# Column modulation, layer 1's weights and rows prepared in layer 0's FFN, w_out kept in SBUF, and a new order of VectorE's steps in a two-layer encoder kernel

### What does this kernel compute?

```python
mod = silu(c) @ w_ada[l] + b_ada[l]                 # six vectors of 1024: sh1, sc1, g1, sh2, sc2, g2
h = rmsnorm(x, norm_mix[l]) * (1 + sc1) + sh1
z = h @ w_in[l]                                     # 1024 -> 2560: q, k, v of A and C, u of B
oa = rmsnorm(dilated_mixture_attention(...), norm_a_out[l])   # A: 6 heads, three dilations
ob = multiscale_pool(ub, w_pool[l], pool_scale[l])            # B: 256 columns
oc = rmsnorm(neighbourhood_attention(...), norm_c_out[l])     # C: 6 heads, 2-D windows
x = x + g1 * (concat([oa, ob, oc]) @ w_out[l])
h2 = rmsnorm(x, norm_ffn[l]) * (1 + sc2) + sh2
gate, up = split(h2 @ w_ffn_in[l])                  # 1024 -> 2 x 2816
x = x + g2 * ((silu(gate) * up) @ w_ffn_out[l])
# after layer 1, the last: rmsnorm(x, norm_final)
```

### What does the change do?

- The normalised rows are only scaled by their root (one tensor_scalar to bf16); modulation is applied after the transpose, where a column of the model is a partition: eight tensor_scalar per tile of 512 tokens, in place in hT and hT3, with the vectors as per-partition scalars. No vector is broadcast for the norms any more; only g1 and g2 still go by way of DRAM.
- In layer 0's FFN stage each finished tile's rows are also normalised for layer 1 (h1_row), transposed (turn "h1") and stored (ht_scr). Layer 1 begins by loading them into hT, and makes no rows, squares or transposes.
- Layer 1's six modulation vectors (48 pieces of w_ada), and the cast of its w_ffn_in, move from the first stages to layer 0's FFN stage, and its first w_in tiles are loaded at that stage's end. The cast has runs of 256 columns in place of 128 and half the DMAs.
- The scaled w_out is written straight into the SBUF tile in which the FFN stage reads it, in the last head pair's steps. The tiles of x, the mixers' output and the first FFN weights are loaded for the FFN stage before the first stage ends.
- Tokens are in natural order in the FFN stage; the strided access is in the product of A, where it was in that of C. The pooling alternates its two channel blocks.
- In a step, the product that normalises a block comes ahead of evictions and background work.

```diff
-    pieces = [(0, 2), (0, 3), (0, 4), (0, 5), (1, 0), (1, 1)] if l == 0 else [(1, 2), (1, 3), (1, 4), (1, 5)]
+    pieces = [(0, 2), (0, 3), (0, 4), (0, 5)] if l == 0 else []
...
-    for k, s in enumerate(spread(8, PAIR_AT[3] + 14, PAIR_AT[4])):
+    for k, s in enumerate(spread(8, PAIR_AT[5] + 3, PAIR_AT[6] - 4)):
...
-    wi_scr = dscr("wi_scr", [2, NJ, 128, 2 * 8 * 128], BF16)
-    wout_scr = dscr("wout_scr", [2, D_, D_], BF16)
+    wi_scr = dscr("wi_scr", [2, NJ // 2, 128, 8 * 2 * 256], BF16)
+    ht_scr = dscr("ht_scr", [8, 128, S_], BF16)
...
+        def load_wi(n):
+            if n >= 3:
+                e.wait_ge(s_fi, 2 * (l * 88 + n - 2))
+            else:
+                e.wait_ge(s_wic, 16 * 16 * (l + 1))
+            e.dma_start(out=wis[n % 3][:, :, :, :], in_=wi_scr[l, n % 11].rearrange("p (k g c) -> p k g c", g=2, k=8)).then_inc(s_wi[n % 3], 16)
...
+        def load_x3(tt):
+            if tt >= 3:
+                e.wait_ge(s_x3o[tt % 3], 64 * (x3_count(l, tt) - 1))
+                if l == 0:
+                    e.wait_ge(s_h2, ROW_NO[(0, "h1", tt - 3, 3)] + 1)
+            if tt == 2:
+                e.wait_ge(s_wop, 22 * (l + 1))
+            e.dma_start(out=xt3s[tt % 3][:, :, :], in_=tile_rows(x_in if l == 0 else xs1, tt)).then_inc(s_x3[tt % 3], 16)
...
             if l == 0:
-                bg_loads(7)
                 for n in range(4):
                     load_x(n)
                 bg_loads(15)
-                store_mod(0, 0)
                 for n in range(4, NX):
                     load_x(n)
-                store_mod(0, 1)
+                for n in range(NX, 32 + 4 + NX):
+                    if n < 32:
+                        load_x(n)
+                    if 4 + NX <= n:
+                        store_rows((l, "TA", n - 4 - NX), 0, n - 4 - NX)
             else:
-                for n in range(NX):
-                    load_x(n)
-            e.wait_ge(s_mst, 16 * (2 if l == 0 else 8))
-            e.dma_start(out=sh1b[:, :], in_=mods_scr[l, 0].partition_broadcast(128)).then_inc(s_ab, 16)
-            e.dma_start(out=A1b[:, :], in_=mods_scr[l, 1].partition_broadcast(128)).then_inc(s_ab, 16)
-            for n in range(NX, 32 + 4 + NX):
-                if n < 32:
-                    load_x(n)
-                if 4 + NX <= n:
-                    store_rows((l, "TA", n - 4 - NX), 0, n - 4 - NX)
+                for tt in range(8):
+                    e.dma_start(out=hT[:, :, tt * 512:(tt + 1) * 512], in_=ht_scr[:, :, tt * 512:(tt + 1) * 512].rearrange("c p n -> p c n")).then_inc(s_hl[tt], 16)
+                for n in range(32):
+                    store_rows((l, "TA", n), 0, n)
 
             def load_v14(G):
                 p, g = divmod(G, 4)
...
+                if s == PAIR_AT[5] + 3:
+                    e.wait_ge(s_un, UT[(l, "QK", 5, 1, 7)]["n"] + 1)
+                    load_x3(0)
+                    load_x3(1)
+                if s == PAIR_AT[5] + 24:
+                    e.wait_ge(s_mo[0], 16 * (12 * l + 11))
+                    e.wait_ge(s_mo[1], 16 * (12 * l + 10))
+                    for i in range(2):
+                        e.wait_ge(s_po[i], 16 * (4 * l + 1))
+                    load_mix(0)
+                if s == PAIR_AT[5] + 30:
+                    load_wi(0)
...
+                    if l == 0 and 1 <= tt <= 6 and j + 2 in ADA_J:
+                        load_ada(tt, ADA_J[j + 2])
+                    if l == 0 and tt in (3, 6) and j == 21:
+                        store_mod(1, tt - 1)
+                    if l == 0 and tt > 0 and j == 10:
+                        e.wait_ge(s_hT3, ROW_NO[(0, "h1", tt - 1, 3)] + 1)
+                        e.dma_start(out=ht_scr[:, :, (tt - 1) * 512:tt * 512].rearrange("c p n -> p c n"), in_=hTn[:, :, :]).then_inc(s_hts, 16)
...
+                for n in range(4):
+                    turn0(n)
                 unit(("AD", 0, 0))
                 unit(("AD", 0, 1))
-            for n in range(4):
-                turn0(n)
+                for n in range(4, 8):
+                    turn0(n)
             for tt in range(8):
                 unit(("QK", 0, 0, tt))
                 unit(("QK", 0, 1, tt))
                 for s in range(4):
                     unit(("TA", 4 * tt + s))
-                    if tt < 7:
-                        turn0(4 * tt + 4 + s)
+                    if l == 0 and tt < 6:
+                        turn0(4 * tt + 8 + s)
 
...
+            def ada_sum(tt):
+                e.wait_ge(s_fD, 8 * tt)
+                e.wait_ge(s_hT3, ROW_NO[(0, "h1", tt - 1, 3)] + 1)
+                for c in range(8):
+                    mm = e.matmul(pb[7][:, 2 * c:2 * c + 2], lhsT=accf[:, c * 128:(c + 1) * 128], rhs=onesf[:, 0:2], start=True, stop=True, skip_group_check=True)
+                mm.then_inc(s_adf, 1)
...
+                    if l == 0 and tt > 0 and 6 <= j <= 9:
+                        turn("h1", tt - 1, j - 6)
+                    if l == 0 and 1 <= tt <= 6 and j == 18:
+                        ada_sum(tt)
...
+            def next_root(tt):
+                if tt > 0:
+                    e.wait_ge(s_h2, ROW_NO[(0, "h1", tt - 1, 3)] + 1)
+                e.wait_ge(s_sqf, 4 * (tt + 1))
+                e.activation(out=rsf[:, :], in_=ssqf[:, :], func=AF.Ln, scale=1.0 / D_, bias=epsc[:, 0:1]).then_inc(s_lf, 1)
+                e.wait_ge(s_lf, tt + 1)
+                e.activation(out=rsf[:, :], in_=rsf[:, :], func=AF.Exp, scale=-0.5).then_inc(s_rsf, 1)
...
-                    if k > 0 or l > 0:
-                        e.wait_ge(s_wos, 16 * (8 * l + k))
+                    if k == 0:
+                        e.wait_ge(s_un, UT[(l, "QK", 5, 1, 7)]["n"] + 1)
                     if k in (3, 4):
-                        e.tensor_tensor(out=obuf[:, :], in0=stg[i % 3][:, :], in1=g1b[:, :], op=ALU.mult).then_inc(s_bgD, 1)
+                        op = e.tensor_tensor(out=wout_sb[:, k, :], in0=stg[i % 3][:, :], in1=g1b[:, :], op=ALU.mult)
                     else:
-                        e.scalar_tensor_tensor(out=obuf[:, :], in0=stg[i % 3][:, :], scalar=cols[:, cb0 + 64 + k:cb0 + 65 + k], in1=g1b[:, :],
-                                               op0=ALU.mult, op1=ALU.mult).then_inc(s_bgD, 1)
+                        op = e.scalar_tensor_tensor(out=wout_sb[:, k, :], in0=stg[i % 3][:, :], scalar=cols[:, cb0 + 64 + k:cb0 + 65 + k], in1=g1b[:, :],
+                                                    op0=ALU.mult, op1=ALU.mult)
...
             def norm_row(n):
-                N = l * 32 + n
-                x = xts[N % NX]
                 s = n % 4
                 if s % 2 == 0:
-                    e.wait_ge(s_rs, N // 2 + 1)
-                if n == 0:
-                    e.wait_ge(s_ab, 32 * (l + 1))
-                e.scalar_tensor_tensor(out=x[:, :], in0=x[:, :], scalar=rs[:, s:s + 1], in1=A1b[:, :], op0=ALU.mult, op1=ALU.mult).then_inc(s_hf, 1)
-                e.wait_ge(s_hf, N + 1)
+                    e.wait_ge(s_rs, n // 2 + 1)
                 if n >= 4:
-                    e.wait_ge(s_tr, N - 3)
-                e.tensor_tensor(out=hrow[n % 4][:, :], in0=x[:, :], in1=sh1b[:, :], op=ALU.add).then_inc(s_h, 1)
+                    e.wait_ge(s_tr, n - 3)
+                e.tensor_scalar(out=hrow[n % 4][:, :], in0=xts[n % NX][:, :], scalar1=rs[:, s:s + 1], scalar2=None, op0=ALU.mult).then_inc(s_h, 1)
+
+            def mod_tile(tt):
+                e.wait_ge(s_mc, MOD_NO[(l, 1)])
+                if l == 0:
+                    e.wait_ge(s_hT, 4 * tt + 4)
+                else:
+                    e.wait_ge(s_hl[tt], 16)
+                for c in range(8):
+                    v = hT[:, c, tt * 512:(tt + 1) * 512]
+                    op = e.tensor_scalar(out=v, in0=v, scalar1=mcol[:, 6 * l + 1, c:c + 1], scalar2=mcol[:, 6 * l, c:c + 1], op0=ALU.mult, op1=ALU.add)
...
-                for u in at.get(s - 1, []):
-                    take(u)
-                for i in BG_AT.get((l, s), []):
-                    background(i)
                 if s in CLOSE_AT:
                     ev = EVS[CLOSE_AT[s]]
                     x = ev[3]
...
                     op.then_inc(s_nm, 1)
+                for u in at.get(s - 1, []):
+                    take(u)
+                for i in BG_AT.get((l, s), []):
+                    background(i)
...
-                t = l * 8 + tt
-                n = 4 * t + s
+                n = ROW_NO[(l, "h2", tt, s)]
                 if s == 0:
-                    e.wait_ge(s_rs3, t + 1)
-                if n >= 1:
-                    e.wait_ge(s_h2, n)
-                e.scalar_tensor_tensor(out=h2f[:, :], in0=xt3s[t % 3][:, s, :], scalar=rs[:, s:s + 1], in1=A2b[:, :], op0=ALU.mult, op1=ALU.mult).then_inc(s_h2f, 1)
-                e.wait_ge(s_h2f, n + 1)
-                if t > 0:
-                    e.wait_ge(s_tr3, n - 3)
-                e.tensor_tensor(out=h2[:, s, :], in0=h2f[:, :], in1=sh2b[:, :], op=ALU.add).then_inc(s_h2, 1)
```

(90 more changed lines are left out.)

399 lines of the change are left out of this document (213 added, 186 removed).

### What does the profiler show before the change?

How to read it: one execution, slowest core, us unless ns; L and a number is a source line. 1 busy time by engine, 2 the same in 40 slices (tenths; PEclk the granted TensorE clock), 3 DMA queues, 4 the chain that set the end, 5 groups by cost and what they waited for, 6 DMA issues and landing times.

```text
span 3993.1 us, 56536 instructions; the slowest of 8 cores (3942.3 to 3993.1 us)
## 1 busy us (share of the span) xinstructions
PE 3309.9 (83%) x20642; PEld 1600.8 (40%) x20642; DVE 1735.9 (43%) x2304; ACT 1398.9 (35%) x2016; POOL 108.9 (3%) x138
## 2 busy tenths in 40 slices
PE   0768788474999999999967688857489999999998
PEld 0325444132444444444433355523244444444444
DVE  2645555354623342334126355545454443344332
ACT  0534446373222122212125355547323222322221
POOL 0000001000000000000000000010000000000000
PEclk9988888686999999999989899878689999999999
DMA  9569999815743444343345899692564444344232
GB/s 166 165 139 155 157 153 148 151 36 158 237 134 107 126 151 122 101 131 122 106 119 158 162 164 141 128 180 56 146 213 127 125 148 119 103 132 149 89 103 76
DMA packets 435212, 539.26 MB, mean 135 GB/s; under 512 B 290176, under 2 KB 327168, under 8 KB 434944
## 3 DMA queue, kind: packets, MB, share of 16 engines
q1 hardware_dynamic: 300432, 464.75, 43.4%
q0 software_dynamic: 124272, 37.32, 10.4%
q10 hardware_dynamic: 10240, 33.56, 3.3%
HBM read 493.14 MB, written 102.81 MB: 149 GB/s over the span
## 4 chain that ended last, share of the span: by engine, by line
PE 66%; DVE 9%; DMA 8%; SPq 6%; ACT 5%; issue 5%; DVEq 0%; ACTq 0%; another core or an unknown queue 0%
PE psall L1020 29%; PE psall L1034 16%; PE psall L994 5%; PE psall L785 5%; PE psall L791 3%; DMA stg<-w_ada 3%; DMA wout_scr<-obuf 2%; DVE xt L1405 2%; DVE hrow L1409 1%; ACT SX L1150 1%; SPq L660 1%; PE psall L949 1%; DVE mixo L1478 1%; PE psall L932 1%; ACT lnd L1165 1%
## 5 line engine op out<-in xcount | busy, mean ns | idle before, releaser
L1020 PE MATMUL psall<-hT,wis 128*128 128x512 bf16 x5632 | 1245.7, 380 | 8.1 <-DVE actb L1526 5.1
L1020 PEld LDWEIGHTS psall<-hT,wis 128*128 128x128 bf16 x5632 | 549.7, 98 | 670.3 <-issue 15.7
L1034 PE MATMUL psall<-wosb,actb 128*128 128x512 bf16 x2816 | 637.7, 387 | 46.5 <-DVE actb L1526 38.6
L1150 ACT ACTIVATE SX<-psall 128x1024 bf16<-128x1024 f32 (+2 forms) x456 | 432.9, 961 | 606.5 <-PE psall L895 196.6
L1526 DVE TENSOR_TENSOR actb<-psall,sil 128x512 bf16<-128x512 f32 x352 | 243.4, 691 | 805.9 <-ACT sil L1231 805.9
L1231 ACT ACTIVATE sil<-psall 128x512 f32<-128x512 f32 x352 | 210.1, 597 | 1015.3 <-PE psall L1020 1012.6
L785 PE MATMUL psall<-hT,wqk 128*128 128x512 bf16 x1536 | 390.0, 402 | 110.8 <-DVE KT L1353 60.9
L1034 PEld LDWEIGHTS psall<-wosb,actb 128*128 128x128 bf16 x2816 | 276.4, 99 | 383.0 <-issue 78.4
L791 PE MATMUL psall<-wT,hT 128*128 128x512 bf16 x1024 | 255.3, 395 | 52.1 <-DMA wT<-w_in 26.9
L785 PEld LDWEIGHTS psall<-hT,wqk 128*128 128x128 bf16 x1536 | 148.4, 102 | 289.6 <-issue 160.0
L994 PE MATMUL psall<-wout_sb,mx 128*128 128x512 bf16 x1024 | 248.3, 387 | 13.5 <-DVE xt L1506 13.5
(11 more groups left out here) (103 smaller groups left out, 2739.7 us busy)
## 6 DMA issues: line engine op xcount, KB each, us to landing
wis<-wi_scr SPq DMA_DIRECT2D x176, 1024.0 KB, 5.1
stg<-w_ada SPq DMA_DIRECT2D x96, 512.0 KB
vu_scr<-vst SPq DMA_DIRECT2D x128, 192.0 KB, 4.4
wi_scr<-w_ffn_in POOLq DMA_DIRECT2D x64, 352.0 KB
xt<-w_ffn_out SPq DMA_DIRECT2D x44, 512.0 KB, 6.9
V<-vu_scr SPq DMA_DIRECT2D x108, 192.0 KB, 7.6
xt<-x SPq DMA_DIRECT2D x32, 512.0 KB, 4.0
mx<-mix_scr SPq DMA_DIRECT2D x16, 1024.0 KB, 8.7
```

The lines of the kernel that those rows point to most:

```text
L1020: mm = e.matmul(pb[(j % 2) * 2 + gi], lhsT=wis[N % 3][:, j % 2, gi, k, :], rhs=hT3[:, k, :], start=(k == 0), stop=(k == 7))
L1034: mm = e.matmul(pb[4 + g % 2], lhsT=actb[:, j, s * 128:(s + 1) * 128], rhs=wosb[:, j, nh * 512:(nh + 1) * 512], start=(j == 0), stop=(j == ...
L1150: e.activation(out=SX[N % NSX][:, :, 0:WDT[s]], in_=both[:, :, 0:WDT[s]], func=AF.Exp).then_inc(s_ex, 1)
```

### How fast was the old version?

| | us |
|---|---|
| time, median of 3 runs (lowest) | 4003.45 (4002.68) |
| the profiled execution: its own time | 3994.63 |
| the profiled execution: span of the slowest core | 3993.1 |
| all cores' spans | 3942.3 to 3993.1 |
| PE busy in 1300 to 1900 (layer 0's FFN) | 585.4 of 600 |
| PE busy in 3200 to 3993 (layer 1's FFN) | 763.0 of 793 |
| PE busy in 330 to 700 (layer 0, attention A) | 304.6 of 370 |
| PE busy in 700 to 1050 (C and the FFN's entry) | 214.8 of 350 |

### Faster or slower?

New time over old: 0.9389, so faster.

The kernel went from 4003.72 to 3761.31 us (medians of four runs each; fastest 4002.68 and 3754.41). The ratio is 0.9389, 95% interval 0.9371 to 0.9408: 242 us faster.

The account below looks back on a forecast made before the run. TensorE was taken to bound both FFN stages, so only time between and around them could shrink: 38 + 15 + 62 + 45 + 70 - 60 = 170 us off, giving 3833 us, range 3760 to 3910.

Parts of the forecast that it names:

- The start: Before the first projection: storing a modulation vector to DRAM and loading broadcasts goes away; 38 us off.
- the FFN entries: Entry of both FFN stages: x loads of 19.76 and 27.11 us leave the chain; about 45 us off.
- the term of 15 us for layer 0: Layer 0's seven tiles behind the first lose two long VectorE passes per row; about 15 us off.
- price of 1 us and more for a row's transposes: Layer 0's FFN: 28 more row transposes, each at most 1.8 us, on the chain nearer 1.
- rows made ahead: Layer 1's entry: with rows ready in DRAM, eight tiles take about 95 us instead of 162; 60 to 65 less.
- the term of 70 us: Mixers, both layers: buffer waits vanish, products go ahead of evictions, background work is less; 70 us off.
- The normalising product ahead of evictions: Mixers: products ahead of evictions, counted within the 70 us over both layers, no size of its own.
- The w_out products: Mixers: VectorE's 85.2 us stand before them, their one buffer being stored, vanishes; within the 70 us.
- less background work: Mixers: one of the reasons given for the 70 us over both layers, no size of its own.
- the sum: Layer 0's FFN: 60 us given back, about 50 for transposes and column sums plus 10 for tail and contention.
- contention: Layer 0's FFN: 10 us lost to the tail and contention from w_ada's 24 MB, casts and row stores.
- the strongest way to no gain: Layer 0's FFN: late w_ada pieces lose 2 us each over 48, mixers give only 20; about 3980 us; within 2% 0.08.

### Why was the prediction wrong in size, and right in direction?

The changed kernel takes 0.9389 of the time (4003.7 to 3761.3 us), 242 us less, where 170 were forecast; by the ratio the time is 3759 us, just outside the range of 3760 to 3910. The main cause of the outcome is that waits around TensorE's work went, not work: TensorE runs the same 20642 matmuls and stands idle for 195 us less (683 to 488). Of the time, 111 us went between the first score and the last value product of the two layers (666.7 to 619.8 and 607.4 to 543.3), 84 where the first projections run (136.5 to 100.9 and 136.7 to 88.6), 41 at the entries of the FFN stages, 35 at the start, 20 in layer 1's FFN, 6 between the layers; 71 were given back in layer 0's FFN. Point by point:

- **The start (38 us forecast, 35 measured) and the FFN entries (45 and 41): right**, by the mechanism that was given, as the chain shows: the store of the modulation vector (27.36 us) and the loads of x (19.76 and 27.11) left it. No kernel takes these parts back alone, nor the natural order of tokens, which came with them.
- **The first projections: the term of 15 us for layer 0 was mis-sized; it is 36.** The prediction saw that VectorE loses two long passes per row, but gave no limit that would hold the gain at 15; one short pass of 748 ns in place of 2.5 us is worth 49 us over 28 rows (an estimate). Its price of 1 us and more for a row's transposes was too high as well: eight follow each other in 0.61 us, 229 ns being the duration of a single one. With the rows scaled in one pass and everything else left as before, this stretch took 108.6 us in place of 136.5. So VectorE's two passes (2.5 us a row, and ScalarE's roots waiting for them) had set its pace. For layer 1, where 62 us were forecast for rows made ahead, 54 were measured (48, and 6 before the first projection); one pass alone gives 20 of them (136.7 to 117.0 us), the ready rows take the stretch to 88.6.
- **The mixers: the term of 70 us was mis-sized, and one of its reasons has the wrong sign.** The normalising product ahead of evictions was counted as a gain. With the old order put back the changed kernel is faster still: 606.6 and 520.4 us in the mixers, where a kernel with the new order took 625.4 and 544.1 on the same chip: a loss of 42 us by these stages, some 33 by whole times. VectorE works in order and now stands for ScalarE's reciprocal (124.0 us; 95.0 with the old order, 79.0 before) with evictions behind it that the next projections need. Without this loss the rest of the change is worth about 147 us here, where 70 were forecast.
- **The w_out products, whose one buffer was to stop holding VectorE: right.** Moving them alone, in the kernel before, took the fourth pair from 102 and 100 us to 77 and 76; a wait for weights then showed behind it, so the whole gained 0.8%. In the changed kernel layer 1's fourth pair falls to 58.6 because its casts are gone as well: with them back it takes 86.3.
- **The first three head pairs: most of the gain stays without a shown cause.** The forecast had only "less background work" for them. In the changed kernel with VectorE's old order they are 47 us shorter in layer 0 and 42 in layer 1. In the kernel before, leaving out layer 1's w_ada pieces and their column sums gave 16 us in layer 1 and 2 in layer 0 (24 and 10 against untouched pairs on the same chip), and longer runs in the casts gave nothing (1.006 of the time). One candidate is untested: the change spreads the 32 pieces that remain in layer 0 over the steps that held 48, and in the kernel before the chain has a wait of 25.71 us for a piece just there. What the windows show is that idle time and the granted clock go together: in layer 1, 64 us idle at 0.88 before, 37 at 0.95 after.
- **Layer 0's FFN: the sum was nearly right (60 forecast, 71 measured), its terms were not.** 50 us were set for TensorE's added transposes and sums, 10 for contention. But a row's transposes take 0.61 us and a sum 1.84, where 1 and 3.56 had been set. Leaving out 42 of 48 pieces of w_ada took 55 us back, and TensorE's additions come to 3.5 us a tile, some 21 in all: the pieces come late, VectorE holds gated products and residual sums behind them, and TensorE stands. This is what was named as the strongest way to no gain, at 2 us per piece; it came at 1.3 (55 us over 42). VectorE's own 1.28 us per piece would give the same number, so lateness is shown by another kernel: with layer 1's casts out of this stage and all pieces kept, the stage lost 35 us.
- **Layer 1's FFN: 20 us that the forecast did not have.** The rows around the turn from column blocks to output groups took two passes each. In the fourth tile TensorE's idle time at this turn fell from 2.92 to 2.17 us, and the two output groups behind it from 11.34 to 9.66. Rows in one pass alone, in the kernel before, gave 10 of the 20 (1073.6 to 1063.4 us).
- **The casts' move** was in the forecast only as contention. With layer 1's casts back in its mixers the ratio is 0.9372, beside the change's own 0.9389, with an interval of 1% around it: 29 us lost there, 35 won in layer 0's FFN.

The Trainium skill, in "VectorE: DVE Perf Modes", section "The perf-mode tier table", says that a tensor_scalar of fp32 in SBUF runs at twice the rate of a tensor_tensor, which stays at one element a cycle. The trace agrees: 748 ns for 1024 columns against 1226. For bf16 the same table has four times the rate; here the in-place modulation of 512 bf16 columns takes 408 ns, and the measurement decides (eight in a row take 2.60 us, as their records overlap). By the cycle breakdown of that page (section "Side-by-side: where the cycles go for N=2048 bf16", an estimate: 150 cycles and 128 more at 0.96 GHz) it would be 290 ns.

The Trainium skill, in "DMA: Bandwidth & Descriptors", section "Specifications", asks for transfers of 512 B or more for line rate. The new casts write runs of 512 B where the old wrote 256 B; no gain showed in the kernel that had only this, 1.006 of the time.

### What carries over to other kernels?

In an engine that works in order, ask of each instruction that is moved forward what it waits for itself: an important product put ahead of cheap evictions made them wait for ScalarE, and cost 33 to 42 us. Background work is priced where its transfers are late, and not only by its own microseconds: 42 pieces of w_ada cost 55 us of TensorE's time in a stage where TensorE had no room, and taking the casts out from beside them gave 35 back with every piece still there; moving casts from one stage to another only moved 30 us of waiting. Before a long wait is put down to a slow transfer, look at when the transfer was issued. And take a group of small matmuls by how fast they follow each other in the timeline, not by count times mean.

### What did the runs show of the hardware?

- Issuing loads took SyncE longer beside casts, and a short store behind them came late: the same twelve loads took 46 us to issue with layer 1's casts beside them and 23 without; the store of the mixers' output behind them landed within 7 us of its issue, but VectorE stood 21.7 us for it (28.3 in layer 0), and TensorE in turn. With no casts beside it that pair ran at 0.99 granted clock and took 58.6 us in place of 86 to 89.
- DMA packets of twice the size at the same place did not help: 1.006 of the time, 1.0019 to 1.0107.
- After a wait the granted clock is lower, and the work after it longer: eight projection matmuls take 1.73 us in a busy stretch and 3.57 us after a wait of 2.8, which is the lower of the two levels, 1.2 GHz.
